# Thirteen RMS norms summed on GpSimd and one TensorE matmul each, with additions and the last tile's stores in another order

**Profiler page.** How to read it: one execution, slowest core, us unless ns; L and a number is a source line. 1 busy time by engine, 2 the same in 40 slices (tenths; PEclk the granted TensorE clock), 3 DMA queues, 4 the chain that set the end, 5 groups by cost and what they waited for, 6 DMA issues and landing times.

```text
span 2594.5 us, 44317 instructions; the slowest of 8 cores (2582.7 to 2594.5 us)
## 1 busy us (share of the span) xinstructions
PE 2416.5 (93%) x12087; PEld 1073.3 (41%) x12328; DVE 1764.7 (68%) x2658; ACT 1547.9 (60%) x3481; POOL 1088.7 (42%) x1226
## 2 busy tenths in 40 slices
PE   2789999999999999999999999999999999999997
PEld 0334444444444444444444444344344444444443
DVE  5564858586766767758748748758758667577573
ACT  3434555555555554756757856856756767667562
POOL 2341727273635443423416415525434344344251
PEclk9878999999999999999999999999999999999998
DMA  9999858686877767345335335345345344353452
GB/s 228 152 216 244 208 179 203 191 214 189 204 213 180 218 172 257 109 130 212 100 120 200 112 123 203 101 131 199 97 147 180 105 154 167 113 178 103 132 169 100
DMA packets 63600, 431.65 MB, mean 166 GB/s; under 512 B 7168, under 2 KB 7168, under 8 KB 25472
## 3 DMA queue, kind: packets, MB, share of 16 engines
q1 hardware_dynamic: 51120, 327.57, 38.4%
q0 software_dynamic: 6192, 40.41, 11.7%
q10 hardware_dynamic: 6048, 60.82, 6.9%
HBM read 418.31 MB, written 73.40 MB: 190 GB/s over the span
## 4 chain that ended last, share of the span: by engine, by line
PE 68%; ACT 10%; DVE 8%; DMA 7%; issue 4%; POOL 1%; DVEq 0%; ACTq 0%; another core or an unknown queue 0%; SPq 0%; POOLq 0%
PE ps L327 40%; PE ps L368 15%; ACT win L728 8%; DVE nmax L949 5%; PE ps L570 4%; DMA wslot<-wbf 3%; PE ps L310 3%; DMA wslot<-wall 2%; PE ps L423 2%; DMA wbf<-wslot 1%; PE ps L529 1%; POOL win L1182 1%; PE ps L386 1%; DVE win L941 1%; ACT ta L686 1%
## 5 line engine op out<-in xcount | busy, mean ns | idle before, releaser
L327 PE MATMUL ps<-hn,wslot 128*128 128x512 bf16 x5521 | 1243.0, 384 | 46.7 <-DVE ta L898 18.3
L898 DVE SCALAR_TENSOR_TENSOR ta<-ps,par_s,ta 128x511 f32<-128x511 f32 (+1 forms) x1408 | 963.1, 742 | 278.3 <-ACT ulast L691 238.1
L327 PEld LDWEIGHTS ps<-hn,wslot 128*128 128x128 bf16 x5632 | 554.4, 99 | 728.9 <-issue 115.6
L686 ACT ACTIVATE ta<-ps,par_s 128x512 f32<-128x512 f32 x704 | 543.1, 777 | 470.2 <-PE ps L327 457.4
L368 PE MATMUL ps<-actb,wslot 128*128 128x512 bf16 x2739 | 682.1, 384 | 24.1 <-DVE h L904 12.4
L1090 POOL TENSOR_TENSOR actb<-ta 128x512 bf16<-128x512 f32 x352 | 451.8, 1284 | 416.7 <-ACT ta L670 411.4
L368 PEld LDWEIGHTS ps<-actb,wslot 128*128 128x128 bf16 x2816 | 258.5, 98 | 330.8 <-issue 89.2
L1080 POOL TENSOR_TENSOR ta<-ta,corr 128x4 f32<-128x4 f32 x308 | 100.7, 327 | 689.3 <-DVE ta L898 688.3
L1182 POOL TENSOR_TENSOR win<-win,rden 128x1024 bf16<-128x1024 f32 (+1 forms) x128 | 238.8, 1866 | 278.5 <-DVE rden L957 278.5
L638 ACT ACTIVATE sq<-h 128x512 bf16<-128x512 f32 x320 | 189.6, 623 | 228.1 <-PE ps L310 119.9
L728 ACT ACTIVATE win<-win,nmax 128x257 f32<-128x257 f32 (+1 forms) x512 | 252.6, 495 | 82.2 <-DVE nmax L949 82.1
(11 more groups left out here) (76 smaller groups left out, 1469.8 us busy)
## 6 DMA issues: line engine op xcount, KB each, us to landing
wslot<-wbf SPq DMA_DIRECT2D x205, 1024.0 KB, 4.9
wslot<-wbf SPq DMA_DIRECT2D x120, 704.0 KB, 4.1
wbf<-wall POOLq DMA_DIRECT2D x21, 1024.0 KB, 17.1
hmid<-h ACTq DMA_DIRECT2D x8, 2048.0 KB, 9.0
h<-hmid ACTq DMA_DIRECT2D x16, 1024.0 KB, 9.9
out<-h ACTq DMA_DIRECT2D x8, 2048.0 KB, 11.8
wslot<-wall POOLq DMA_DIRECT2D x11, 1024.0 KB, 26.9
wbf<-wslot SPq DMA_DIRECT2D x11, 1024.0 KB, 16.8
```

What stands on the lines that cost most here:

```text
L327: mm = pe.matmul(ps[ch % 6][:, :], wslot[s][:, kc * 512 + sub * 128: kc * 512 + sub * 128 + 128], hn[:, kc, :], start=(kc == 0), stop=(kc ...
L686: act.activation(out=TA[k % 4][:, ag, :], in_=ps[ch % 6][:, :], func=AF.Identity, bias=pc(cb_col(l, jj, ag)), scale=pc(cw_col(l, 2, jj, ag ...
L898: dve.scalar_tensor_tensor(out=TA[k % 4][:, ag, sh:512], in0=ps[ch % 6][:, 0:512 - sh], scalar=pc(cw_col(l, tap, jj, ag)), in1=TA[k % 4][: ...
```

**Starting point.**

| | value |
|---|---|
| Time before | 2639.29 us, median of 2 runs (2594.59 and 2683.98) |
| The profiled execution: its time, span of its slowest core | 2595.57 us, 2594.5 us |
| Spans of the 8 cores in it | 2582.7 to 2594.5 us |
| Granted TensorE clock, mean of each core | 0.975 to 0.988 |
| TensorE matmuls busy | 2416.5 us, 93% of the span |
| VectorE, ScalarE, GpSimd busy | 1764.7, 1547.9, 1088.7 us |
| Chain that ended last, by engine | PE 68%, ACT 10%, DVE 8%, DMA 7%, issue 4% |
| Norm matmuls (L310) | 305 records, 109.4 us busy, 2.7% of the chain |
| Squares (L638) | 320, 623 ns each on average |

**Computes.**

```python
def rms_norm(x, g):
    xf = x.astype(jnp.float32)
    y = xf * lax.rsqrt(jnp.mean(xf * xf, axis=-1, keepdims=True) + RMS_EPS)
    return (y * g.astype(jnp.float32)).astype(x.dtype)
...
    h = x
    for i in range(DEPTH):
        hn = rms_norm(h, norm_mix[i])
        if i % N_MIXERS == 0:
            mix = pool_mixer(hn, ...)
        else:
            mix = swa_sink_attention(hn, ...)
        h = h + mix
        hn = rms_norm(h, norm_ffn[i])
        h = h + conv_glu_ffn(hn, ...)
    return rms_norm(h, norm_f)
```

**Modification.** The eight squares of the norms P of tiles 3 to 15 are added up by GpSimd in seven additions (`square_sum`, f32, the last one rounding to bf16 into a square buffer), and TensorE sums the result over channels with one matmul (`norm_sum_mm`); a square waits for the GpSimd addition that frees its buffer. In attention windows the squares of P move from stages 16 to 18 to stages 7 to 14. In pooling windows the matmul stands after matmul 84 of the out-projection, and the pieces of the out-projection between the pooling and norm matmuls are cut anew; VectorE does the additions into h (`ffn_add`) 3 and 5 earlier. For the last tile GpSimd scales three of the eight chunks, a table load of ScalarE is asked for earlier, and the output is stored in four parts instead of one. Two declarations (the f32 tile `acc` of 128x512 and the semaphore `g_ns`) are left out here.

```diff
@@ -193,6 +194,15 @@
                 norms.append(("F", f))
         norm_no = {key: i for i, key in enumerate(norms)}
         RS = {"P": rsP, "N": rsN, "F": rsF}
+
+
+        summed = [key for key in norms if key[0] == "P" and key[1] >= 3]
+        sum_no = {key: i for i, key in enumerate(summed)}
+
+        def norm_mms(i):
+
+            return sum(1 if key in sum_no else 8 for key in norms[:i])
+
         GAIN = {("P", 0): 0, ("N", 0): 1, ("P", 1): 2, ("N", 1): 3, ("F", 1): 4}
 
 
@@ -290,8 +300,15 @@
                 if f == NT:
                     sp.wait_ge(l_cast, 16 * NCAST)
                 sp.dma_start(out=wslot[s][:, 0:ncols], in_=wbf_d[:, off:off + ncols]).then_inc(l_w[s], 16)
+            f = NF - 1
+            sp.wait_ge(v_fin, 5)
+            sp.dma_start(out=out_d[f - NT][:, 1536:2560], in_=hb[f % 3][:, 3:5, :]).then_inc(st_h[f % 3], 16)
+            sp.wait_ge(g_fin, 8 * (f - NT) + 2)
+            sp.dma_start(out=out_d[f - NT][:, 2560:3584], in_=hb[f % 3][:, 5:7, :]).then_inc(st_h[f % 3], 16)
+            sp.wait_ge(g_fin, 8 * (f - NT) + 3)
+            sp.dma_start(out=out_d[f - NT][:, 3584:4096], in_=hb[f % 3][:, 7, :]).then_inc(st_h[f % 3], 16)
             for i in range(3):
-                sp.wait_ge(st_h[i], 16 * len(range(i, NF, 3)))
+                sp.wait_ge(st_h[i], 16 * (len(range(i, NF, 3)) + (3 if i == f % 3 else 0)))
 
 
         def tensor_program():
@@ -308,6 +325,17 @@
 
                         pe.wait_ge(v_sc, 32 * (f - 1 - NT) + 30)
                 pe.matmul(ps[norm_bank(kind, f)][:, :], ones_bf[:, :], sqb[(8 * i + c) % 3][:, :], start=(c == 0), stop=(c == 7)).then_inc(pe_nrm, 1)
+
+            def norm_sum_mm(kind, f):
+
+                i = norm_no[kind, f]
+                pe.wait_ge(g_ns, 7 * sum_no[kind, f] + 7)
+                pe.wait_ge(a_ln, i)
+                if attn_window(f - 2):
+
+                    pe.wait_ge(v_sc, 32 * (f - 1 - NT) + 30)
+                pe.matmul(ps[norm_bank(kind, f)][:, :], ones_bf[:, :], sqb[(8 * i + 7) % 3][:, :], start=True,
+                          stop=True).then_inc(pe_nrm, 1)
 
             def in_projection(l, f):
                 for j in range(11):
@@ -391,16 +419,21 @@
                 m = f + 1
                 out_first(f)
                 pool_mms(m, 0, 4)
-                for c in range(8):
-                    norm_mm("P", f + 2, c)
-                    out_projection(f, 44 + 3 * c, 47 + 3 * c)
-                out_projection(f, 68, 80)
+                if ("P", f + 2) in sum_no:
+                    out_projection(f, 44, 84)
+                    norm_sum_mm("P", f + 2)
+                    out_projection(f, 84, 92)
+                else:
+                    for c in range(8):
+                        norm_mm("P", f + 2, c)
+                        out_projection(f, 44 + 3 * c, 47 + 3 * c)
+                    out_projection(f, 68, 92)
                 for j in range(4):
                     pool_mms(m, 4 + j, 5 + j)
-                    out_projection(f, 80 + 5 * j, 85 + 5 * j)
+                    out_projection(f, 92 + 4 * j, 96 + 4 * j)
                 for c in range(8):
                     norm_mm("N", m, c)
-                    out_projection(f, 100 + 5 * c, 105 + 5 * c)
+                    out_projection(f, 108 + 4 * c, 112 + 4 * c)
                 out_projection(f, 140, 176)
 
             def q_mms(m, j, lo, hi):
@@ -547,9 +580,8 @@
                             fill(f, at, at + 2)
                             at += 2
                         pv(t, st - 3)
-                    if st >= 17 and f + 2 < NF:
-                        for c in range(3):
-                            norm_mm("P", f + 2, 3 * (st - 17) + c)
+                    if st == 17 and f + 2 < NF:
+                        norm_sum_mm("P", f + 2)
                     fill(f, at, FILL_TO[st])
                 for d in range(8):
                     s, loaded, got = piece("o", m, d // 4)
@@ -570,9 +602,6 @@
                         mm = pe.matmul(ps[b][:, :], wslot[s][:, kc * 512 + (d % 4) * 128: kc * 512 + (d % 4) * 128 + 128],
                                        hn[:, kc, :], start=(kc == 0), stop=(kc == KC - 1))
                     mm.then_inc(pe_o, 1)
-                    if d == 0 and f + 2 < NF:
-                        norm_mm("P", f + 2, 6)
-                        norm_mm("P", f + 2, 7)
                     if d >= 2:
                         norm_mm("N", m, d - 2)
                 out_projection(f, 132, 138)
@@ -625,22 +654,26 @@
                     act.wait_ge(v_y, 8 * f + 8)
                     act.dma_start(out=h1_d[f], in_=hb[f % 3][:, :, :]).then_inc(st_h[f % 3], 16)
                 else:
-                    if f < NF - 1:
-                        act.wait_ge(g_fin, 8 * (f - NT) + 8)
-                    else:
-                        act.wait_ge(v_fin, 8)
+                    act.wait_ge(g_fin, 8 * (f - NT) + 8)
                     act.dma_start(out=out_d[f - NT], in_=hb[f % 3][:, :, :]).then_inc(st_h[f % 3], 16)
 
             def square(kind, f, c, chunk):
                 k = 8 * norm_no[kind, f] + c
                 if k >= 3:
-                    act.wait_ge(pe_nrm, k - 2)
+
+                    i, was = divmod(k - 3, 8)
+                    if norms[i] not in sum_no:
+                        act.wait_ge(pe_nrm, norm_mms(i) + was + 1)
+                    elif was < 7:
+                        act.wait_ge(g_ns, 7 * sum_no[norms[i]] + max(was, 1))
+                    else:
+                        act.wait_ge(pe_nrm, norm_mms(i) + 1)
                 act.activation(out=sqb[k % 3][:, :], in_=hb[f % 3][:, chunk, :], func=AF.Square).then_inc(a_sq, 1)
 
             def rstd(kind, f):
                 i = norm_no[kind, f]
                 dst = RS[kind]
-                act.wait_ge(pe_nrm, 8 * i + 8)
+                act.wait_ge(pe_nrm, norm_mms(i + 1))
 
                 if kind == "P" and f >= 1:
                     if f - 1 < NT:
@@ -763,14 +796,11 @@
                         turned_out(t, st - 2)
                     if st < 16:
                         exps(t, st)
-                    elif f + 2 < NF:
-                        if st == 16:
+                    if f + 2 < NF and 7 <= st < 15:
+                        if st == 7:
                             act.wait_ge(l_h[(f + 2) % 3], 32 * ((f + 2) // 3 + 1))
-                        for c in range(3):
-                            square("P", f + 2, 3 * (st - 16) + c, 3 * (st - 16) + c)
+                        square("P", f + 2, st - 7, st - 7)
                 if f + 2 < NF:
-                    square("P", f + 2, 6, 6)
-                    square("P", f + 2, 7, 7)
                     rstd("P", f + 2)
                 for d in range(8):
                     act.wait_ge(v_ho, 8 * t + d + 1)
@@ -795,11 +825,19 @@
                 elif f + 1 < NF:
                     attention_window(f)
                 else:
+
+                    act.activation(out=lnt[:, :], in_=epst[:, 0:1], func=AF.Ln)
                     for d in range(8):
                         act.wait_ge(v_y, 8 * f + d + 1)
                         square("F", f, d, d)
+                        if d >= 5:
+                            act.wait_ge(a_sq, 8 * norm_no["F", f] + d + 1)
+                            act.activation(out=hb[f % 3][:, d, :], in_=hb[f % 3][:, d, :], func=AF.Identity,
+                                           scale=pc(P_G + 8 * GAIN["F", 1] + d)).then_inc(a_fg, 1)
                     rstd("F", f)
-            store_h(NF - 1)
+
+            act.wait_ge(v_fin, 3)
+            act.dma_start(out=out_d[NT - 1][:, 0:1536], in_=hb[(NF - 1) % 3][:, 0:3, :]).then_inc(st_h[(NF - 1) % 3], 16)
 
         def fixes(f, jj):
 
@@ -913,17 +951,15 @@
                 unit_out(m, 0)
                 ffn_add(f, 1)
                 ffn_add(f, 2)
-                for j in range(6):
+                for j in range(5):
                     pool_add(m, j)
                 ffn_add(f, 3)
-                for j in range(6, 8):
+                for j in range(5, 8):
                     pool_add(m, j)
                 ffn_add(f, 4)
+                ffn_add(f, 5)
                 dve.wait_ge(v_hm, 8 * m + 8)
-                for c in range(4):
-                    ffn_in(m, c)
-                ffn_add(f, 5)
-                for c in range(4, 8):
+                for c in range(8):
                     ffn_in(m, c)
                 ffn_add(f, 6)
                 ffn_add(f, 7)
@@ -1053,7 +1089,7 @@
                     for d in range(8):
                         ffn_add(f, d)
                     dve.wait_ge(v_y, 8 * f + 8)
-                    for c in range(8):
+                    for c in range(5):
                         scaled("F", f, c, hb[f % 3][:, c, :], v_fin)
 
 
@@ -1108,7 +1144,8 @@
                                    op=ALU.add).then_inc(g_add, 1)
 
             def final_scale(f, c):
-                pool.wait_ge(a_fg, 8 * (f - NT) + c + 1)
+
```

(23 more changed lines are left out.)

**Predicted.** TensorE was taken to set the order of work, except inside attention stages (ScalarE and VectorE loop). Of 20 us from matmuls 3 were lost; 17 plus 6.5 at the end, about 24 of 2594.6, gave 2571 us, range 2556 to 2592.

**Effect.** Change in run time: -0.5%.

Over all executions the changed kernel took 2580.11 us (median of 26) against 2594.8 us (median of 25) of the kernel before. A die whose cores run at a lower clock disturbs some executions; by the undisturbed ones alone the ratio is 0.995, with a 95% interval of 0.9935 to 0.9966: 0.3 to 0.7% faster, clear of no change, and far from 2%. The profiled execution took 2578.98 us.

A forecast was written before the change was run, and what follows sets the result against it.

The forecast's parts named there:

- the 49 norm matmuls: Seven attention windows, tiles 9 to 15: removing seven ones-matmuls of 0.22 us each gives back 1.54 us a window.
- The stages keep their cadence: Attention stages: a 0.63 us square and a 1.06 us GpSimd add fit idle times of 0.76 and 1.71 us.
- The rival: Attention windows: squares and GpSimd adds wait for each other, stretching eight stages by 0.6 us, 34 us; no separate chance given.
- The 42 matmuls fewer: Six pooling windows, tiles 3 to 8: seven ones-matmuls fewer give back 1.54 us in each window.
- the term that was too small: Pooling windows: norm ends some 2 us later, delaying pooling outputs and residual adds; 3 us of the 20 lost.
- a step that failed in kind: Pooling windows: the 7.6 us of waits for additions into h do not shrink despite the new order.
- The end: After the last tile: early table load, shared scaling and a split store together save about 6.5 us.
- The first term: At the end: the table load of 1.28 us leaves the chain, counted as 1.3 us.
- The second: At the end: VectorE scales five chunks in place of eight, GpSimd beside it, saving 1.8 us.
- The third: At the end: the 2 MB store becomes parts of at most 0.75 MB that start earlier, saving 3.5 us.

**Why the prediction was right in direction and too large in size.**

The forecast was 2571 us, 24 us less than before, with a range of 2556 to 2592 us. The time fell into the range, and the kernel did get faster, but by 13 us by the ratio of 0.995 (0.9935 to 0.9966) and by 15.5 us by the stretches of the traces.

**The main cause of the gain** is the 49 norm matmuls that TensorE no longer does in the seven attention windows. They were put at 7 x 1.54 = 10.8 us; the windows became 11.1 us shorter (748.4 to 737.3 us), and with the matmuls alone put back, all else as changed, they took 747.9 us and the kernel 2589.11 us. That step was right in mechanism and size. What missed lies in the six pooling windows (3.4 us for a forecast of 6.2) and at the end (1.0 us for 6.5).

**The stages keep their cadence.** It was said that a square of 0.63 us and an addition of about 1.06 us would fit into idle times of 0.76 and 1.71 us. The trace shows 0.24 and 0.60 us of idle time left beside an addition of 1.16 us, and stages of 3.74 us as before. The rival, stages stretched by 0.6 us to a time of 2605 us, did not come about.

**The pooling windows: the waits were seen, their weight was not.** The 42 matmuls fewer were put at 9.2 us. Of this 3 us were taken as lost, because the norm would end about 2 us later and the additions into h would keep their waits. The six windows gave 3.4 us, so the loss was 5.8 us: that is the term that was too small. The norm's table load came 3.3 us later (21.5 us into the window and no longer 18.2 us). In five of the six windows TensorE's waits grew from 7.6 us to 11.1 us: those for additions into h shrank only to 6.0 us, and 3.7 us for ScalarE's pooling outputs and 1.4 us for GpSimd's sum came on top. That is 3.5 of the 4.9 us lost in these five; for the rest no listed wait stands. Behind it lies a step that failed in kind: the new order was taken to be worth nothing and the sum to be the gain. With the sum taken out of these windows and the new order of the additions and of the out-projection's pieces kept, no such wait was left and the windows took 45.11 us each, against 46.30 us with both and 46.83 us with neither. The order gives 1.7 us, and the sum costs 1.2 us more than its seven matmuls bring. With the sum only from tile 9 on the kernel took 2568.78 us, ratio 0.9899 (0.9877 to 0.9922), the shortest time of all that were measured.

**The end: the largest error.** It was put at 6.5 us: 1.3 us for the table load, 1.8 us for sharing the scaling with GpSimd and 3.5 us for storing in parts. It gave 1.0 us. The first term was right: with only the table load early, the end went from 57.11 to 55.78 us. The second had the wrong sign: VectorE and GpSimd were taken to work side by side, but five VectorE multiplications took 6.50 us beside GpSimd and eight took 5.39 us without it. (The 5.39 us had been read as 0.08 + 4.71 us, which made this term only some 0.2 us smaller.) The third was real and hidden: with VectorE scaling all eight chunks and the store still in parts, the end took 52.70 us, 3.1 us less than with one store. In the changed kernel the slow multiplications held back the first part until 5.26 us after scaling began, and the gain was gone. A kernel with the sum only from tile 9 on and VectorE scaling alone was not measured.

The Trainium skill, SBUF — State Buffer, "SBUF: two separate sides", says that VectorE and GpSimd share one pair of memory ports as an exclusive lock, which a VectorE operation with two inputs in SBUF takes for its whole length against a GpSimd operation that reads SBUF. The trace agrees: the multiplications read the tile and the norm from SBUF, the two engines' operations followed each other, and each of VectorE's first three ended 0.55 us after a GpSimd one, with 1.74 to 1.85 us on the record in place of 0.74 us. Which of the two goes first the trace leaves open: VectorE's first record begins 0.04 us before GpSimd's, and yet GpSimd's ran through first.

**What to carry to other kernels.**

Before work is moved from a full TensorE to an idle engine, ask for each place when that engine can start, how long its chain is, and who waits for the end of it: the same sum was worth its 1.5 us in a window where it had eight stages of time, and cost 1.2 us in one where it had to be ready after 21 us. Two engines that each look idle do not help each other if they block each other; time the operations side by side before splitting a chain's last step between them. And of changes that go together, measure the parts: here a new order was worth 1.7 us a pooling window, and the sum beside it hid most of that.

**What the runs showed of the hardware.**

VectorE and GpSimd take turns on f32 operations with two SBUF inputs. Three and three of them took 5.2 us, from 2565.85 to 2571.03 us, not far from the 3 x 0.67 + 3 x 1.26 = 5.8 us that they would have taken one engine after the other, and well above the 3.8 us of GpSimd's three alone.

The same shows in a pooling window, in both directions. A VectorE operation of 128x1024 (L898) that began 0.21 us after one of GpSimd's additions of squares took 2.02 us. Another one of the same kind, which began at 696.44 us, took 1.21 us, and it was GpSimd's window sum, begun 0.01 us after it, that took 2.12 us, where the next one took 1.06 us.

The last store of 2 MB ended 6.5 us after the last multiplication when issued whole (2570.32 to 2576.80 us) and 3.4 us after it in four parts, of which the first was issued 3.2 us before that multiplication ended.
